# Forgetting attention: the token tiles of each head pair taken from the last to the first

## What was changed

Within each pair of heads, step t now takes token tile 3 - t % 4 in place of t % 4, so that the steps have 512, 384, 256, 128 keys instead of 128, 256, 384, 512. Every engine's part follows; the places of the steps in the list, the waits, the buffers and the order of the pairs stay. The wait for a pair's keys stays with its first step.

```diff
+        def fox_tile(t):
+            return NT - 1 - t % NT
...
                 elif step == "pair_exp":                       # ScalarE
-                    keys = P * (n % NT + 1)
+                    keys = P * (fox_tile(n) + 1)
...
                 elif step == "pair_turned":
-                    keys = P * (n % NT + 1)
+                    keys = P * (fox_tile(n) + 1)
...
                 elif step == "pair_exp":                       # VectorE
                     dve.wait_ge(s_fscore, n + 1)
-                    dve.tensor_reduce(peak[:], two[1][:, :, 0:P * (n % NT + 1)], AX_X, ALU.max, negate=True)\
+                    dve.tensor_reduce(peak[:], two[1][:, :, 0:P * (fox_tile(n) + 1)], AX_X, ALU.max, negate=True)\
                        .then_inc(s_fpeak, 1)
                 elif step == "pair_norm":
-                    keys = P * (n % NT + 1)
+                    keys = P * (fox_tile(n) + 1)
...
             def pair_scores(t):                                # TensorE
-                p, i = t // NT, t % NT
+                p, i = t // NT, fox_tile(t)
                 keys, tok = P * (i + 1), slice(P * i, P * i + P)
...
-                if i == 0:
+                if t % NT == 0:
                     taken(pe, GROUP0[UNIT["fox_k"]] + p)
...
             def pair_turn(t):
-                i = t % NT
+                i = fox_tile(t)
...
             def pair_values(t):
-                p, i = t // NT, t % NT
+                p, i = t // NT, fox_tile(t)
```

## The computation

```python
c = jnp.cumsum(jax.nn.log_sigmoid(fpre), axis=1)
def block(args):                      # one block of 128 tokens, i = 0..3
    qi, ci, i = args
    logits = einsum('bhqd,bhkd->bhqk', qi, kf) + ci[..., :, None] - c[..., None, :]
    logits = where(kpos[None, :] <= qpos[:, None], logits, -inf)
    p = softmax(logits, axis=-1)
    return einsum('bhqk,bhkd->bhqd', p, vf)
```

## Where the time went without the edit

| | |
|---|---|
| median of 3 runs | 928.72 us (928.69 to 930.3) |
| profiled execution, its span | 927.5 us |
| PE busy | 912.7 us (98%) |
| DVE busy, ACT busy | 579.2 us (62%), 437.4 us (47%) |
| the chain that ended last | PE 90%, DVE 5%, ACT 2% |
| granted TensorE clock | 9 tenths or more in all 40 slices |
| scores start, t = 8, 9, 10 | 145.82, 153.85, 161.52 us |
| one maximum on 256 / 384 keys (two heads) | 682 / 952 ns |
| one exponential on 256 / 384 keys (one head) | 470 / 577 ns |
| TensorE's waits, whole span | 3.1 us act_lo L1356, 2.0 us ml_den L1433, 1.1 us ones L743, 0.7 us x_prob L1419, 0.3 us w_lo L1136 |

### Its profile

The page is one execution under the profiler, slowest core; times in us unless marked ns, Lnnn a source line. Parts: engine busy times, 40 slices in busy tenths (PEclk is TensorE's granted clock), DMA queues, the critical chain, the costliest instruction groups (busy, mean ns, idle before and its releaser), DMA issues.

```text
span 927.5 us, 11990 instructions
## 1 busy us (share of the span) xinstructions
PE 912.7 (98%) x4594; PEld 756.2 (82%) x4594; DVE 579.2 (62%) x1048; ACT 437.4 (47%) x762; POOL 21.9 (2%) x44
## 2 busy tenths in 40 slices
PE   8999999999999999999999999999999999999996
PEld 6878778777787888889888788988888888888885
DVE  5534777433557654777344644668847965884797
ACT  6544466534534324335334543366446445543654
POOL 5000000000000000000000000000000000000002
PEclk9999999999999999999999999999999999999999
DMA  7411221122201452333521342130432162033202
GB/s 277 136 35 57 91 92 60 42 81 92 90 2 46 161 203 90 114 137 114 182 91 46 104 169 92 46 135 3 144 129 92 61 211 92 1 137 136 90 1 92
DMA packets 44689, 92.11 MB, mean 99 GB/s; under 512 B 1764, under 2 KB 1864, under 8 KB 44632
## 3 DMA queue, kind: packets, MB, share of 16 engines
q1 hardware_dynamic: 43048, 86.02, 26.7%
q0 software_dynamic: 1568, 5.32, 1.7%
q10 hardware_dynamic: 16, 0.00, 0.0%
HBM read 89.24 MB, written 2.10 MB: 98 GB/s over the span
## 4 chain that ended last, share of the span: by engine, by line
PE 90%; DVE 5%; ACT 2%; issue 1%; DMA 1%; SPq 0%; ACTq 0%; DVEq 0%
PE bank L1540 65%; PE bank L1579 14%; PE bank L1646 1%; PE bank L1673 1%; PE bank L1758 1%; DVE w_lo L1132 1%; PE bank L1592 1%; PE bank L1704 1%; PE bank L1658 1%; PE bank L1690 1%; PE bank L1733 1%; DMA stage<-in_w_in 1%; PE bank L1720 1%; ACT w_hi L830 1%; DVE h_tok L1179 0%
## 5 line engine op out<-in xcount | busy, mean ns | idle before, releaser
L1540 PE MATMUL bank<-act_hi,w_hi 128*128 128x512 f32 (+1 forms) x640 | 247.8, 387 | 0.1
L1540 PE MATMUL bank<-act_hi,w_lo 128*128 128x512 f32 (+1 forms) x640 | 242.8, 379 | 0.0
L1540 PE MATMUL bank<-act_lo,w_hi 128*128 128x512 f32 (+1 forms) x640 | 242.4, 379 | 0.0
L1132 DVE TENSOR_TENSOR w_lo<-stage,w_hi 128x1024 fp32r<-128x1024 f32 x136 | 162.3, 1235 | 58.7 <-ACT w_hi L830 58.4
L830 ACT ACTIVATE w_hi<-stage 128x1024 fp32r<-128x1024 f32 x136 | 136.4, 1051 | 98.2 <-PE bank L1579 38.3
L1540 PEld LDWEIGHTS bank<-act_hi,w_lo 128*128 128x128 f32 x640 | 120.3, 188 | 23.1
L1540 PEld LDWEIGHTS bank<-act_hi,w_hi 128*128 128x128 f32 x640 | 120.6, 188 | 22.3 <-DVE w_lo L1132 0.6
L1540 PEld LDWEIGHTS bank<-act_lo,w_hi 128*128 128x128 f32 x640 | 120.6, 188 | 21.3
L1540 PE MATMUL bank<-w_hi,act_hi 128*128 128x512 f32 x192 | 76.1, 397 | 3.4 <-DVE act_lo L1356 3.1
L1136 DVE SCALAR_TENSOR_TENSOR w_lo<-stage,gain_col,w_hi 128x512 fp32r<-128x512 f32 x88 | 60.2, 746 | 24.8 <-ACT w_hi L830 24.8
L1540 PE MATMUL bank<-w_hi,act_lo 128*128 128x512 f32 x192 | 74.9, 390 | 0.0
(11 more groups left out here) (293 smaller groups left out, 1358.5 us busy)
## 6 DMA issues: line engine op xcount, KB each, us to landing
stage<-in_w_in SPq DMA_DIRECT2D x20, 1024.0 KB, 4.8
stage<-in_w_mlp_in SPq DMA_DIRECT2D x16, 1024.0 KB, 5.1
stage<-in_w_mlp_out SPq DMA_DIRECT2D x16, 1024.0 KB, 5.6
stage<-in_w_xkv SPq DMA_DIRECT2D x8, 1024.0 KB, 4.9
stage<-in_w_mix_out SPq DMA_DIRECT2D x4, 1024.0 KB, 4.8
stage<-in_w_xq SPq DMA_DIRECT2D x4, 1024.0 KB, 5.2
stage<-in_w_xo SPq DMA_DIRECT2D x4, 1024.0 KB, 4.8
x_tok<-in_x SPq DMA_DIRECT2D x4, 512.0 KB, 8.3
```

The source lines that it names most:

```text
L1132: dve.tensor_tensor(w_lo[:, r:r + 2, :], stage_pair(pair), w_hi[:, r:r + 2, :].bitcast(F32), ALU.subtract).then_inc(s_low, 1)
L1540: ins = pe.matmul(dst, still[q], moving[q], start=(k == 0 and q == 0), stop=(k == nk - 1 and q == 2))
```

## On the chip

Run time stayed within half a per cent, up by 0.49%.

The reversed order took 934.21 us (median of 6 runs, 932.14 to 935.48), against 929.12 us for the kernel before (6 runs, 928.54 to 930.59): a ratio of 1.0049, with a 95% interval of 1.0039 to 1.006. The medians differ by 5.1 us. The ratio is not that of the medians; it stands for about 4.6 us (3.6 to 5.6 us). Either way the kernel is slower, clear of the noise. The profiled execution took 933.9 us, and its span was 931.8 us, where it was 927.5 us before.

The account below looks back on a forecast made before the run. TensorE was taken to bound the kernel; about 1.3 us more waiting in the third pair and perhaps 0.3 us in the second were summed to about 1.5 us, giving 930.2 us, range 928.6 to 931.9 us.

Parts of the forecast that it names:

- only waits can move: Attention on TensorE: no instruction is added or removed, so only waits for the exponentials change, about 1.5 us in all.
- step 10: Third step of the third pair: its scores wait about 1.3 us more for the second step's exponentials.
- the last pair: Fourth pair of heads: no weight splits stand in the way, so no cost was counted.
- both larger tiles cost: Third pair: the first step's longer maximum and exponentials add 1.4 us, the second's about 0.3 and 0.2 us.
- the first tile's 1.4 us: Third pair, first step, 512 keys for 128: longer maximum and two longer exponentials, with 0.8 us left after give-back.
- the second step's own: Third pair, second step, 384 keys for 256: about 0.3 us more maximum and 0.2 us more exponential.
- step 6: Third step of the second pair: same pattern with about 1 us of slack, costing perhaps 0.3 us.
- step 2: Third step of the first pair: the prediction named no wait and counted no cost there.
- TensorE's own work is the same: Each pair of heads: TensorE's scores, turns and values sum to the same in either order.
- the cost is the waiting alone: Whole kernel: the loss consists of TensorE's added waits only, about 1.5 us, with no other term.

## Review

### Why the forecast missed

The main cause of the 5.1 us is that TensorE waits for exponentials before the third step of a pair, 4.0 us in the profile where it was 0.3 us. The largest tile now comes first, and its maximum and exponentials push back weight splits, which stand in the same queues ahead of the second step's maximum. Putting those splits behind the second step, with the reversed order kept, brought the kernel back to 929.46 us, against 929.05 us before the change.

The forecast was 930.2 us, in a range of 928.6 to 931.9 us; measured were 934.21 us. These lines show the push in the second and third pair: the start of the first step's scores (PE), of its maximum, and of the weight splits behind it. First the kernel before, then the kernel after (timelines of 114 to 122, 145 to 153, 115 to 123 and 148 to 155 us, and VectorE's of 145 to 170 us for the last line):

```profile
114.51 0.33 PE L1646 MATMUL bank<-fk_hi,fq_hi 64*128 64x128 f32 x2
115.47 0.42 DVE L1402 TENSOR_REDUCE peak<-bank 128x2 f32<-128x256 f32 x1
117.98 2.74 DVE L1136 SCALAR_TENSOR_TENSOR w_lo<-stage,gain_col,w_hi 128x512 fp32r<-128x512 f32 x4 [1.50 <-ACT w_hi L830]
...
145.75 0.33 PE L1646 MATMUL bank<-fk_hi,fq_hi 64*128 64x128 f32 x2
147.66 0.42 DVE L1402 TENSOR_REDUCE peak<-bank 128x2 f32<-128x256 f32 x1
150.17 2.74 DVE L1136 SCALAR_TENSOR_TENSOR w_lo<-stage,gain_col,w_hi 128x512 fp32r<-128x512 f32 x4 [1.50 <-ACT w_hi L830]
```

```profile
115.26 0.50 PE L1650 MATMUL bank<-fk_hi,fq_hi 64*128 64x512 f32 x2
116.72 1.23 DVE L1406 TENSOR_REDUCE peak<-bank 128x2 f32<-128x1024 f32 x1 [1.09 <-PE bank L1652]
120.68 2.74 DVE L1140 SCALAR_TENSOR_TENSOR w_lo<-stage,gain_col,w_hi 128x512 fp32r<-128x512 f32 x4 [2.14 <-ACT w_hi L834]
...
148.19 0.50 PE L1650 MATMUL bank<-fk_hi,fq_hi 64*128 64x512 f32 x2
149.65 1.23 DVE L1406 TENSOR_REDUCE peak<-bank 128x2 f32<-128x1024 f32 x1 [1.04 <-PE bank L1652]
153.62 2.74 DVE L1140 SCALAR_TENSOR_TENSOR w_lo<-stage,gain_col,w_hi 128x512 fp32r<-128x512 f32 x4 [2.14 <-ACT w_hi L834]
```

| from the start of the first step's scores | maximum starts | first split starts |
|---|---|---|
| second pair, before and after | 0.96 and 1.46 us | 3.47 and 5.42 us |
| third pair, before and after | 1.91 and 1.46 us | 4.42 and 5.43 us |

- **That only waits can move, and that they are for the exponentials before the third step: right for TensorE's work, but not for its clock (last point).** No work was added. The wait before step 10 grew, the last pair has none, and TensorE's waits for the mLSTM's `ml_den` are 2.0 us as before.
- **That both larger tiles cost, the first more than the second: right.** With the first step alone large (512, 256, 384, 128 keys) the kernel took 931.31 us; with the second alone large (128, 384, 256, 512), 929.48 us, against 929.05 us before the change.
- **That step 10, in the third pair, waits 1.3 us more, as the small tile ahead gives back part of the first tile's 1.4 us and leaves 0.8 us: nearly right.** It waited 1.83 us for 0.27 us, 1.6 us more. The push is 1.0 us. Before the change VectorE was late there, and the maximum started 1.91 us behind its scores; now it waits for the 512 keys of scores and starts after 1.46 us. So 0.45 us of the 1.4 us came back. The other 0.5 us is the second step's own, as forecast.
- **That step 6, in the second pair, costs only 0.3 us: the step that failed.** It waited 1.83 us, where it had not waited. The slack was read rightly as about 1 us (the exponentials ended at 129.27 us, and the scores started at 130.19 us). The 0.3 us is the 1.3 us of step 10 less that slack, and this push is too small here: in the second pair nothing comes back. Before the change the maximum already started 0.96 us behind its scores, and 512 keys of scores now hold it up to 1.46 us. So the push is 1.95 us: 0.8 us of the longer maximum, 0.6 us of the longer exponentials, and 0.5 us of the later start. With 0.5 us of the second step's own, less 0.9 us of slack, that gives 1.5 us, near the 1.6 us for which the matmuls there stand still. After the change both pairs start from their scores, and so they wait the same.
- **That step 2, in the first pair, costs nothing: left out of the sum.** It waited 0.38 us. The first split there starts 5.4 us behind the first step's scores, where it was 3.4 us. Two things hid most of this push: a slack of 1.3 us, and TensorE's own way to the third step's scores, which grew from 12.9 to 14.2 us, as no pair stands ahead whose turns and values shrink.
- **That TensorE's own work is the same, so that it reaches the third step's scores no sooner: right in the second and third pair.** From the first step's scores to the point where it could start the third's, it takes 15.7 us in the second and the third pair, before and after. It does not hold for every order. With only the third pair reversed, so that the pair before it still ended with 512 keys, these are 17.2 us; the wait before step 10 was 0.78 us, and the kernel took 929.72 us.
- **That the cost is the waiting alone: a term was missing.** In the profile after, the granted clock fell to 0.57 between 166 and 170 us, right behind the second long wait, and 24 matmuls took 7.08 us for 5.5 us. The waits make 3.7 us and the clock about 1.5 us, together 5.2 us, which is near the 5.1 us of the medians. The fastest execution after, 932.14 us at a mean granted clock of 0.998, lies only 3.6 us above the fastest before, as the waits alone would have it; the other five took 933.78 to 935.48 us at 0.994 to 0.997. Of these five, it is known of the profiled one alone where the clock was lost.

The waits alone were thus 3.7 us longer where about 1.6 us were summed up: 1.5 us of the difference is step 6, 0.4 us step 2 and 0.3 us step 10. That alone put the fastest execution, with its clock near full, above the range.

In-order queues are what the splits need to do harm. The trace shows it: the maximum of the 384-key step starts at 163.17 us, straight behind a split, although its scores' last matmul started at 156.79 us. The Trainium skill, page "TensorE: Matmul & The Clock Gate", section "Architectural detail: the array is 16× 32×32, not 1× 128×128", says that ScalarE and VectorE take their queues strictly in order; this trace agrees.

### What to carry to other kernels

Where small steps share in-order queues with bulk work, count the slack from the end of each step's input to the point at which its result is wanted, in the new order, for each step and in each repetition of the pattern; the sum of the work does not show it. Here the same reordering pushed the splits by 1.0 us in one pair of heads and by 1.95 us in another. A shorter item ahead gives time back only if the queue, and not the item's own input, is what the next one waits for. If a reordering opens such a wait, look first at what stands ahead in the queue and is not yet wanted: moving four lots of weight splits behind the second step of their pairs took the loss away (929.46 us, against 929.05 us before the change).

### What the hardware showed that I had not expected

Behind a stall of TensorE the clock fell, and the fall cost nearly as much as the stall. The profile of the reversed kernel has two stalls of the same 1.83 us between weight loads. Behind the first, at 132.5 us, the granted clock stayed at 1.00; behind the second, at 165.4 us, it was 0.57 for 4 us, at a price of 1.5 us. The Trainium skill, page "TensorE: Matmul & The Clock Gate", section "What's actually happening", names two levels, 1.2 GHz idle and 2.4 GHz busy; this trace agrees, as matmuls that followed each other by 0.23 us did so by 0.43 us there.

That the stall causes the fall isn't shown. With the stall before step 6 removed and the one before step 10 left (1.82 us), the profile has the full clock behind it, and three of that kernel's seven executions had a mean granted clock of 0.998 or more. With all of them removed the attention ran at full clock, and with two of 1.4 us as well. What decides between two stalls of equal length stays open.

The clock also falls where the change has no part. In the profiles of three of the kernels that were tried the granted clock was 0.94 over the first 30 us, before any attention, where it was 1.00 in the kernels before and after. And eight of 31 executions of the kernel before took 930.4 to 931.2 us at a mean granted clock of 0.996 or 0.997, where the other 23 took 928.5 to 930.0 us, all but one of them at 0.998 or 0.999. 0.002 of the clock over 929 us is 1.9 us. So two executions can differ by some 2 us through the clock alone, and the fastest executions of each kernel compare the waits more cleanly.
